# Mixer outputs turned by transfers through DRAM instead of on TensorE, in an eight-core decoder layer; the seam and the beginning in another order

### What does this kernel compute?

```python
def _swiglu(x, w13, w2):
    gate, up = jnp.split(x @ w13, 2, axis=-1)
    return (jax.nn.silu(gate) * up) @ w2

def _mixer(h, S0, buf_k, buf_v, ...):
    qa, ka, va, hq, hf, hi, hg = jnp.split(h @ w_in, offs, axis=-1)
    oa, nk, nv = ...      # window of 128, grouped heads, sinks, ALiBi; or with the cache
    oa = _rms_norm(oa, attn_norm_g)                      # 512 wide
    oh, S = _hgrn2(silu(hq), 1 - f, hi, log f, S0)       # chunks of 64, state 4 x 128 x 128
    oh = _rms_norm(oh, hgrn_norm_g) * silu(hg)           # 512 wide
    return concatenate([oa, oh], -1) @ w_out, S, nk, nv

x = _layer_norm(ALPHA * x + 0.5 * _swiglu(x, ffn1_w13, ffn1_w2), ln1_g, ln1_b)
x = _layer_norm(ALPHA * x + _mixer(x, ...), ln2_g, ln2_b)
x = _layer_norm(ALPHA * x + 0.5 * _swiglu(x, ffn2_w13, ffn2_w2), ln3_g, ln3_b)
```

### What does the change do?

`oan` and `orb` of every block are each stored to the new DRAM tensor `mxd` and read back by SyncE's transposing transfers into the halves of `mixT`; `out_mm` moves from stage 12 to stage 13, and the stages of the layer norm behind it move by one, but for each unit's last block, whose steps are drawn together. The second half of the very last block (8, 3) is still turned by TensorE. In phase 1, group 0, the first two blocks' down products are interleaved in four PSUM banks (`down_four`). At the seam and at the beginning, waits and loads are put in another order. The diff, without declarations, the matching lines of the sample block in `mix_tr`/`ev_x`, and the row stores that move by one step with the norm; `square_a` also waits for the store of the block two before it (`d_mxa`).

```diff
--- before.py
+++ after.py
@@ -479,6 +484,24 @@
                              start=(j == 0), stop=(j == NJ - 1))
             i.then_inc(p_d.h, p_d.t(key))
 
+        def down_four(i):
+            keys = [(m, h) for m in range(2) for h in range(2)]
+            P = {}
+            for j in range(NJ):
+                e.wait_ge(v_d.h, v_d["P", i, "u", j, 1])
+                if j == 0 or wq(j) != wq(j - 1):
+                    e.wait_ge(d_w2[wq(j)].h, d_w2[wq(j)][0])
+                for m, h in keys:
+                    if j == 0:
+                        P[m, h] = dense(("P", i, "d", m, h), v_r)
+                    n = e.matmul(P[m, h][:], lhsT=hTp[:, j, m * 128:(m + 1) * 128], rhs=Wbig[:, j * 1024 + h * 512:j * 1024 + (h + 1) * 512],
+                                 start=(j == 0), stop=(j == NJ - 1))
+                    if j == NJ - 1:
+                        n.then_inc(p_d.h, p_d.t(("P", i, "d", m, h)))
+                if j == 10:
+                    x_tr_p1(("x", i + 1, 0))
+            x_tr_p1(("x", i + 1, 1))
+
         def phase1(i):
             if i == 0:
                 e.wait_ge(v_m.h, v_m["id"])
@@ -494,10 +517,11 @@
                     k = W13OF[j]
                     e.wait_ge(d_w13[k].h, d_w13[k][0])
                 gu(("P", i, "g", j, c), ("P", i, "u", j, c), W13R, j * 2048, Xp[i % 2], CH[c][0], CH[c][1])
-            for m in range(5):
+            if i == 0:
+                down_four(i)
+            for m in range(2 if i == 0 else 0, 5):
                 for h in range(2):
-                    first = m == 0 and h == 0
-                    down(("P", i, "d", m, h), hTp, m, h, (lambda j: ("P", i, "u", j, 1)) if first else None, 0 if i == 0 else None)
+                    down(("P", i, "d", m, h), hTp, m, h, (lambda j: ("P", i, "u", j, 1)) if m == 0 and h == 0 else None, None)
                 x_tr_p1(("x", i + 1, m))
 
         def proj(u, s):
@@ -648,16 +672,17 @@
 
         def mix_tr(u, m):
             bank(TB, a_t, ("mt", u, m))
-            e.wait_ge(v_m.h, v_m[u, "oan", m])
-            for c in range(4):
-                e.transpose(psb[TB][:, c * 128:(c + 1) * 128], oan[m % 2][:, c * 128:(c + 1) * 128], identb[:])
             e.wait_ge(v_m.h, v_m[u, "orb", m])
             for c in range(4):
                 i = e.transpose(psb[TB][:, 512 + c * 128:512 + (c + 1) * 128], orb[:, c * 128:(c + 1) * 128], identb[:])
             i.then_inc(p_t.h, p_t.t(("mt", u, m)))
 
         def out_mm(u, m):
-            e.wait_ge(a_t.h, a_t["mt", u, m])
+            e.wait_ge(d_mta.h, d_mta[u, m])
+            if (u, m) == (8, 3):
+                e.wait_ge(a_t.h, a_t["mt", u, m])
+            else:
+                e.wait_ge(d_mto.h, d_mto[u, m])
             if u == 0:
                 e.wait_ge(g_m.h, g_m["wo", 7])
             for h in range(2):
@@ -667,7 +692,9 @@
                 i.then_inc(p_d.h, p_d.t((u, "wo", m, h)))
 
         def prompt_steps(u, s):
-            w = who(u, s, 12)
+            w = who(u, s, 13)
+            if u == 8 and s == 24:
+                w = (8, 3)
             if w:
                 out_mm(*w)
             w = who(u, s, 4)
@@ -685,9 +712,8 @@
             w = who(u, s, 9)
             if w:
                 rec_o(*w)
-            w = who(u, s, 11)
-            if w:
-                mix_tr(*w)
+            if u == 8 and s == 23:
+                mix_tr(8, 3)
 
         def sample_steps(s):
             if s == 6:
@@ -976,12 +1005,11 @@
                 key = ("ke",) + w
                 e.wait_ge(p_t.h, p_t[key])
                 e.copy(out=KendTok[:].rearrange("p h t -> p (h t)"), in_=psb[TB][:, 0:512]).then_inc(a_t.h, a_t.t(key))
-            w = who(u, s, 12)
-            if w:
-                key = ("mt",) + w
-                pu, pm = (w[0], w[1] - 1) if w[1] else ((w[0] - 1, 3) if w[0] > 1 else (0, 0))
-                e.wait_ge(p_d.h, p_d[pu, "wo", pm, 1])
-                ev_x(key, mixT[:])
+            if u == 8 and s == 24:
+                key = ("mt", 8, 3)
+                e.wait_ge(p_d.h, p_d[8, "wo", 2, 1])
+                e.wait_ge(p_t.h, p_t[key])
+                e.copy(out=mixT[:, 4:8, :], in_=psb[TB][:, 512:1024].rearrange("p (k t) -> p k t", k=4)).then_inc(a_t.h, a_t.t(key))
             w = who(u, s, 7)
             if w:
                 square_a(*w)
@@ -1254,7 +1280,7 @@
             e.wait_ge(g_m.h, g_m[u, "rr", m])
             if u > 1 or m:
                 pu, pm = (u, m - 1) if m else (u - 1, 3)
-                e.wait_ge(p_t.h, p_t["mt", pu, pm])
+                e.wait_ge(d_mxo.h, d_mxo[pu, pm])
             for h in range(4):
                 hs = slice(h * 128, (h + 1) * 128)
                 i = e.scalar_tensor_tensor(out=orb[:, hs], in0=Y[:, hs], scalar=ssr[:, 8 + h:9 + h], in1=G[:, m, hs], op0=ALU.mult, op1=ALU.mult)
@@ -1338,26 +1364,34 @@
 
         def m_ln(u, s):
             S_ = 1.0 / ALPHA
-            w = who(u, s, 13)
+            w = who(u, s, 14)
             if u == 0 and s == 22:
                 w = (0, 0)
             if w:
                 for h in range(2):
                     ln_r((w[0], "M", w[1]), (w[0], "wo", w[1], h), h, S_)
             w = who(u, s, 14)
+            if not w or w[1] < 3:
+                w = who(u, s, 15)
+                if w and w[1] == 3:
+                    w = None
             if u == 0 and s == 23:
                 w = (0, 0)
             if w:
                 ln_bn((w[0], "M", w[1]), [(w[0], "wo", w[1], h) for h in range(2)])
             w = who(u, s, 15)
+            if not w or w[1] < 3:
+                w = who(u, s, 16)
+                if w and w[1] == 3:
+                    w = None
             if u == 0 and s == 24:
                 w = (0, 0)
             if w:
                 ln_a((w[0], "M", w[1]), lnb, d_lnb, 0 if w[0] == 0 else None)
-                if w[1] == 3 or w[0] == 0:
+                if w[1] >= 2 or w[0] == 0:
                     ln_b((w[0], "M", w[1]), lnb)
-            w = who(u, s, 16)
-            if w and w[1] < 3:
+            w = who(u, s, 17)
+            if w and w[1] < 2:
                 ln_b((w[0], "M", w[1]), lnb)
 
         def f_ln(u, s):
@@ -1408,10 +1442,11 @@
 
         for i in range(NP1):
             phase1(i)
-        for k in range(4, 11):
-            e.wait_ge(d_cst[k].h, d_cst[k][0])
         for u in range(NU):
             for s in range(NS):
+                if u == 0 and s == 6:
+                    for k in range(4, 11):
+                        e.wait_ge(d_cst[k].h, d_cst[k][0])
                 if u == 0:
                     sample(s)
                 if u == 1 and s == 0:
@@ -1538,20 +1573,14 @@
                 load_xb(("x", i + 1, m + 2))
                 rstd((i, m))
                 row_store_b(e, (i, m))
-                if i == 4 and m < 2:
-                    e.dma_start(out=ckb[m][:], in_=ck_in[8 * m:8 * m + 8].rearrange("b w f -> w b f")).then_inc(d_ck[m].h, d_ck[m].t(0))
                 if i == 4 and m in (2, 3):
-                    g = m - 2
-                    if g == 0:
-                        e.wait_ge(g_m.h, g_m["cv1"])
-                    else:
-                        e.wait_ge(d_cvl.h, d_cvl[0])
-                    e.dma_start(out=CV[:, :, g, 0:64], in_=cv_in[:, :, g * 64:(g + 1) * 64].rearrange("b w f -> w b f")).then_inc(d_cvl.h, d_cvl.t(g))
+                    q = m - 2
+                    e.dma_start(out=ckb[q][:], in_=ck_in[8 * q:8 * q + 8].rearrange("b w f -> w b f")).then_inc(d_ck[q].h, d_ck[q].t(0))
 
         for k, js in enumerate(W13G):
             a, b = js[0], js[-1] + 1
-            if k == 2:
-                e.wait_ge(d_xs0[4].h, d_xs0[4][0])
+            if k in (1, 2):
+                e.wait_ge(d_xs0[k + 1].h, d_xs0[k + 1][0])
             e.dma_start(out=W13R[:, a * 2048:b * 2048].rearrange("p (j f) -> p j f", j=b - a),
                         in_=w13["a"][a:b].rearrange("j p f -> p j f")).then_inc(d_w13[k].h, d_w13[k].t(0))
         e.memset(small[:, 20:24], -0.5).then_inc(g_m.h, g_m.t("expo"))
@@ -1580,8 +1609,13 @@
 
         SCALES = {10: (0,), 12: (1,), 15: (2, 3), 16: (4, 5), 17: (6,), 18: (7,)}
 
+        e.wait_ge(g_m.h, g_m["cv1"])
+        for g in range(2):
+            if g:
+                e.wait_ge(d_cvl.h, d_cvl[0])
+            e.dma_start(out=CV[:, :, g, 0:64], in_=cv_in[:, :, g * 64:(g + 1) * 64].rearrange("b w f -> w b f")).then_inc(d_cvl.h, d_cvl.t(g))
         e.wait_ge(p_d.h, p_d[0, "f", 0])
-        LOADS = {11: ("M", 0), 15: ("M", 1), 16: ("F", 0), 18: ("F", 1), 19: ("M", 2), 20: ("F", 2), 22: ("F", 3), 23: ("M", 3)}
+        LOADS = {12: ("M", 0), 15: ("M", 1), 16: ("F", 0), 18: ("F", 1), 19: ("M", 2), 20: ("F", 2), 22: ("F", 3), 24: ("M", 3)}
         LOADS0 = {16: ("F", 0), 18: ("F", 1), 19: ("M", 0), 20: ("F", 2), 22: ("F", 3)}
         for u in range(NU):
             for s in range(NS):
@@ -1708,6 +1746,8 @@
                 e.dma_start(out=dsc[:], in_=cst_d[:, C_DSC:C_DSC + 64]).then_inc(d_cst[6].h, d_cst[6].t(0))
```

(64 more changed lines are left out.)

### Where does the old version spend its time?

How to read it: one execution, slowest core, us unless ns; L and a number is a source line. 1 busy time by engine, 2 the same in 40 slices (tenths; PEclk the granted TensorE clock), 3 DMA queues, 4 the chain that set the end, 5 groups by cost and what they waited for, 6 DMA issues and landing times.

```text
span 2532.8 us, 42914 instructions; the slowest of 8 cores (2522.1 to 2532.8 us)
## 1 busy us (share of the span) xinstructions
PE 2458.5 (97%) x14704; PEld 1315.9 (52%) x14704; DVE 1190.6 (47%) x2083; ACT 772.1 (30%) x1285; POOL 399.8 (16%) x581
## 2 busy tenths in 40 slices
PE   6999999999997999999999999999999999999997
PEld 4757566665754544444444444444444444444573
DVE  1242322324233554564664664754744754745624
ACT  2212111111214324334344244244154253253120
POOL 1020101102020120220210311301301301202201
PEclk9999999999998999999999999999999999999999
DMA  9959954556678964577655654664565466455531
GB/s 161 184 135 149 221 92 71 121 75 128 89 179 198 280 198 157 155 211 230 159 161 180 168 174 137 167 182 152 138 191 173 134 177 167 132 184 141 171 101 58
DMA packets 197615, 397.72 MB, mean 157 GB/s; under 512 B 90960, under 2 KB 109520, under 8 KB 195152
## 3 DMA queue, kind: packets, MB, share of 16 engines
q1 hardware_dynamic: 162320, 290.42, 38.3%
q0 software_dynamic: 35088, 104.58, 22.6%
HBM read 340.77 MB, written 111.41 MB: 179 GB/s over the span
## 4 chain that ended last, share of the span: by engine, by line
PE 90%; DMA 4%; DVE 2%; issue 1%; SPq 1%; ACT 1%; POOL 0%; POOLq 0%; another core or an unknown queue 0%; DVEq 0%; ACTq 0%
PE ps L463 24%; PE ps L467 24%; PE ps L478 23%; PE ps L512 6%; PE ps L666 4%; PE ps L523 3%; DMA row<-xin 1%; DMA Xu<-x2b 1%; PE ps L597 1%; DMA x2b<-row 1%; DMA xs<-xin 1%; PE ps L610 1%; DMA row<-wout 1%; SPq L1799 1%; ACT L805 0%
## 5 line engine op out<-in xcount | busy, mean ns | idle before, releaser
L463 PE MATMUL ps<-Xu,ring 128*128 128x512 bf16 x1584 | 377.7, 382 | 22.8 <-ACT qT L848 9.7
L467 PE MATMUL ps<-Xu,ring 128*128 128x512 bf16 x1584 | 374.5, 379 | 0.0
L478 PE MATMUL ps<-Wbig,hT 128*128 128x512 bf16 x1584 | 352.9, 380 | 0.0
L478 PE MATMUL ps<-Wbig,hTp 128*128 128x512 bf16 x1320 | 289.3, 379 | 1.6 <-DMA Wbig<-w2a 1.6
L1125 DVE TENSOR_TENSOR hT<-tg,ps 128x512 bf16<-128x512 f32 x198 | 135.9, 686 | 322.6 <-PE ps L467 284.3
L463 PE MATMUL ps<-Xp,W13R 128*128 128x320 bf16 x1760 | 277.7, 301 | 5.5 <-DMA W13R<-w13a 4.1
L1125 DVE TENSOR_TENSOR hTp<-silp,ps 128x320 bf16<-128x320 f32 x220 | 106.8, 487 | 363.2 <-PE ps L467 363.2
L467 PE MATMUL ps<-Xp,W13R 128*128 128x320 bf16 x1760 | 276.5, 300 | 0.0
L467 PEld LDWEIGHTS ps<-Xu,ring 128*128 128x128 bf16 x1584 | 155.2, 98 | 187.8 <-issue 1.4
L463 PEld LDWEIGHTS ps<-Xu,ring 128*128 128x128 bf16 x1584 | 149.5, 98 | 195.6 <-issue 32.6
L478 PEld LDWEIGHTS ps<-Wbig,hT 128*128 128x128 bf16 x1584 | 152.1, 98 | 174.8 <-issue 1.6
(11 more groups left out here) (173 smaller groups left out, 2368.2 us busy)
## 6 DMA issues: line engine op xcount, KB each, us to landing
ring<-scr_w13b SPq DMA_DIRECT2D x176, 512.0 KB, 3.7
ring<-scr_win SPq DMA_DIRECT2D x92, 512.0 KB, 4.8
ring<-scr_w13a SPq DMA_DIRECT2D x44, 512.0 KB, 4.6
x1d<-row SPq DMA_DIRECT2D x33, 512.0 KB, 3.2
row<-x1d POOLq DMA_DIRECT2D x33, 512.0 KB, 4.7
x2d<-row SPq DMA_DIRECT2D x33, 512.0 KB, 5.0
row<-x2d POOLq DMA_DIRECT2D x33, 512.0 KB, 5.4
y<-row SPq DMA_DIRECT2D x33, 512.0 KB, 5.1
```

What stands on the lines that cost most here:

```text
L463: i = e.matmul(P[:, 0:hi - lo], lhsT=W[:, o + kc * 256:o + kc * 256 + 128], rhs=X[:, kc, lo:hi], start=(kc == 0), stop=(kc == 7))
L467: i = e.matmul(P[:, 0:hi - lo], lhsT=W[:, o + kc * 256 + 128:o + kc * 256 + 256], rhs=X[:, kc, lo:hi], start=(kc == 0), stop=(kc == 7))
L478: i = e.matmul(P[:], lhsT=H[:, j, m * 128:(m + 1) * 128], rhs=Wbig[:, j * 1024 + h * 512:j * 1024 + (h + 1) * 512], start=(j == 0), stop=( ...
```

### How long did it take before?

| what | before |
|---|---|
| time, median of 3 runs | 2543.29 us (2541.6 to 2736.21) |
| profiled execution: its own time, span of its slowest core | 2534.34 us, 2532.8 us |
| spans of the eight cores | 2522.1 to 2532.8 us |
| granted clock of the eight cores | 0.991 to 0.994 |
| busy share: TensorE, VectorE, ScalarE, GpSimd | 97%, 47%, 30%, 16% |
| 900 to 2390 us: TensorE busy, granted clock, DMA share | 1474.63 of 1490 us, 1.00, 0.57 |
| 780 to 820 us (seam): TensorE busy, granted clock, DMA share | 29.85 of 40 us, 0.87, 0.73 |
| 0 to 20 us: TensorE busy | 3.04 of 20 us |
| transposing transfers `Xu<-x2b`, 28 of 256 KB: median from issue to landing | 4.2 us |
| ScalarE's copies `mixT<-ps`, 33: mean of one | 1012 ns |

### What did the forecast say?

TensorE was taken to bound the prompt units. Savings of 25 us (transposes), 10 (seam) and 2 (beginning), less 2 for turned halves, gave 35 us off 2,542: 2,507 us, between 2,492 and 2,528.

### Did it help?

About level: a run takes 0.27% more time than it did.

The changed kernel takes 2548.38 us (median; before, in the same comparison, 2542.74 us). The ratio of the two is 1.0027, with a 95% interval of 1.0015 to 1.0038: 6.9 us slower (4 to 10), where 35 us less had been forecast. It is inside 2%, but outside the range of 2,492 to 2,528 us. (About every third execution on eight cores shows a second, slower state of the chip, before and after; the ratios leave those out, the medians don't.)

The account below looks back on a forecast made before the run.

Parts of the forecast that it names:

- Nothing on another engine matters until TensorE waits for it: Prompt units: TensorE, busy 1,474.6 of 1,490 us, bounds the stage, so an instruction taken off it shortens the run by its pace.
- The transposes were put at 97 ns each: Mixer blocks: 260 of the 128x128 transposes leave TensorE, 97 ns each at pace, 25 us saved.
- Of 17 us of waits at the seam, 10 were to come back: Seam: qT, row and orb waits are 17 us; spreading weight pieces and moving VectorE's constants wait saves 10 us.
- The beginning was to give 2: Beginning of the kernel: W13R and Wbig waits are 5.7 us, of which 2 us were counted as saved.
- The turned halves were to cost 2 us: SyncE's queue: 65 halves stored and turned; some turns late behind layer norm rows, 2 us added in all.
- The counter-case named: Every block: turned halves reach TensorE late, 2 us more in each of 33 blocks, 66 us; no separate chance given.

### Why was the prediction wrong?

The main cause: the change puts each mixer output product one step later, and with it the VectorE operation that reads it out of PSUM. In its new step the product (3.5 us) is issued ahead of the recurrence's state product, for which VectorE waits at the head of its next step: in one such step it sat idle for 3.93 us. Only behind the state, reduction and mask work does it read the output product, and behind that, in the steps with down products, a feed-forward product. So the PSUM banks, of which four rotate, come free late, and TensorE waits for them in every prompt unit: 9.0 us for the banks of the output products and 16.3 us for those of feed-forward products, 25.3 us where it had been 6.2. Shifting the steps alone, with nothing turned by transfers, made the kernel 30 us slower (ratio 1.0119); taking that one VectorE operation first in its step, with all else as changed, made the changed kernel 22 us faster, 2526.68 us, and cut these waits from 25.3 to 5.3 us.

Point by point:

- *"Nothing on another engine matters until TensorE waits for it"* was right, but the sum then had no term for the product's later step. It counted the added transfers as the only thing that could make TensorE wait. This is the step that failed: the shift cost about 25 us (24.8 us by the units of the run with the shift alone, of which 19.1 us are listed waits), and it was in the forecast with nothing. The profile before had the sign: eight waits of 0.8 us (`PE ps L463 <- DVE row L1093: 6.2, 8, 0.8`) for that same operation, one in each prompt unit, say that bank release already had no slack.
- *The transposes were put at 97 ns each, 25 us in all.* 97 ns is busy time over count, and the busy time of a short group holds the tail of its last instruction, which the next group's start covers: a group of four is busy for 0.39 us, but the next one starts 0.23 us after it. From start to start they are 56 ns apart, so 260 were worth 14.5 us; issuing all 264 twice cost 14.2 us. This term was too large by 11 us.
- *Of 17 us of waits at the seam, 10 were to come back.* The beginning was to give 2. The part taken alone (beginning and seam) gave 11.7 us (7 to 16), near the 12 of those two terms, but the split was another, so the nearness is luck. Before unit 0 the changed kernel won 9.3 us: 5.0 by the second group of phase 1, of which 3.4 are an earlier first product (17.2 us instead of 20.6), and most of the rest is the row wait in front of unit 0's first product, which went (3.2 us in the mean of the cores). At the beginning it was the first blocks of x that came sooner (the wait for x0r fell from 16.2 to 12.8 us) and the wait for Wbig that went (3.5), while that for W13R rose from 2.3 to 4.5. These figures carry some 4 us of scatter: two other kernels whose program is that of before up to there reached unit 0 at 765.3 and 766.4 us, where before it was 762.4. Unit 0 itself got longer. In the changed kernel the wait for orb (3.3 us) went there and qT fell from 10.3 to 5.7, but the weight ring rose from 0.5 to 5.8, KT from 1.0 to 2.8. So 11 us of the 17 went, but 7 us of other waits came in their place. SyncE's queue issues in order, and it is still at 32 small cache stores, behind eight state loads, when TensorE wants the next weights. The chain of waits of the changed kernel there, one pair of lines out of many of the same kind (start, us, what):

```profile
777.68 0.96 SPq L1867
...
786.49 0.42 SPq L1867
...
793.18 5.63 DMA ring<-scr_w13a
```

  The stores (L1867) fill the time from 777.7 to about 793 us, and the weights land at 798.8. Before, the longer waits for row and qT hid most of this: on the same core TensorE came out of its qT wait at 789 us instead of 772, and the stores ended at 801 instead of 793. The same ring wait appeared with beginning and seam changed alone.
- *The turned halves were to cost 2 us.* In the prompt units it was less: on six of the eight cores none of the 32 products waited, on two cores one did, 0.6 and 0.4 us. But the first block of all, in unit 0, waited 7.4 us in the mean, since its two stores and two turns follow one another through a busy queue. Against that stands the orb wait of 3.3 us, which only the transposes of that block had, so that the first block cost 4 us net. The chain of waits there:

```profile
876.66 6.77 DMA mxd<-oan
...
886.17 6.49 DMA mxd<-orb
...
892.72 10.76 DMA mixT<-mxd
```

  Each turn waits for the landing of its store, the second store is issued behind the first turn, and the last turn takes 10.76 us where the median is 4.0, beside 2 MB and more of norm weights and masks issued just ahead of it. The turning as a whole was still a gain: with TensorE doing it in the otherwise changed kernel, the time was 2560.31 us, about 10 us more.
- *The counter-case named was late turned halves in every block, 2,573 us.* A loss did come in every prompt unit, but by another way, and with the transfers on time.

The sum as measured: +25 for the shift by the units of its run, or +30 by its ratio, -14.5 for the transposes, -11.7 for beginning and seam, +4 net for the first block's turn: 3 to 8 us, against 6.9 measured (4 to 10). The terms come from different runs, and each carries some us of scatter; the signs of the first three are each shown by a run of their own.

The Trainium skill, "TensorE: Matmul & The Clock Gate", section "Wait — 56ns, not 53.3ns?", gives 55.6 ns from start to start for a warm matmul of 128 columns; the trace agrees, with 55.6 ns (1.78 us for 32) at the granted clock of 1.00. "Perfetto Trace Analysis", section "Identifying the Most-Contended Engine", in the same skill says that the busy share of matmuls is no good measure of how close a kernel is to its roofline, because pipelined instructions look smaller in the trace. In this trace busy time over count is no good price for one instruction either: it gives 97 ns where the distance from start to start is 56.

### What carries over to other kernels?

Price a TensorE instruction that is to be removed by its distance to the next one's start, not by busy time over count: for short groups of small matmuls the two differ here by a factor of almost two (97 and 56 ns). When a product moves to another step, follow what frees its PSUM bank on the other engine, in that engine's order, and look there for waits of even a fraction of a microsecond that recur; they mark a release without slack. Then move the reader first: in the changed kernel one VectorE operation taken ahead of its neighbours was worth 22 us, more than the 14.5 us of the 260 transposes. See also what stands behind the moved operation on that engine: 16.3 of the 25.3 us of waits were for another norm's read.

### What did the runs show that had not been expected?

- Listed waits understate a pause: the shift alone shows 19.1 us more of them, but costs 24.8 us by the units. The shortest of these waits that is listed is 0.18 us, and shorter pauses at the ends of groups add up unlisted.
- Store and turn through DRAM of 128 KB took 4.0 to 4.3 and 4.0 us (medians), and in the busy passage around 880 us it took 6.8, 6.5 and 10.8 us.
- 44,720 more packets, from 65 stores and 65 turned transfers, held up the weights by little: `ring<-scr_w13b` lands in 3.9 us, before in 3.7. No cost of this in time is seen: with the turned transfers taken out again the kernel was slower.
